# Gathers one expert ahead instead of two, and the last residual additions on GpSimd instead of VectorE, in a mixture-of-experts encoder block

**Profile.** How to read it: one execution, slowest core, us unless ns; L and a number is a source line. 1 busy time by engine, 2 the same in 40 slices (tenths; PEclk the granted TensorE clock), 3 DMA queues, 4 the chain that set the end, 5 groups by cost and what they waited for, 6 DMA issues and landing times. The chain is left out here.

```text
span 3166.2 us, 43951 instructions
## 1 busy us (share of the span) xinstructions
PE 2911.8 (92%) x17902; PEld 2103.5 (66%) x17902; DVE 1772.8 (56%) x2191; ACT 1260.4 (40%) x1386; POOL 353.1 (11%) x252
## 2 busy tenths in 40 slices
PE   8989889889889799999929999999999999999993
PEld 3466466466466688557727777777777777777772
DVE  2147247157156411134577777777777777777765
ACT  2232222222222312003415555555555555555553
POOL 1020020010010000121100101110111111011000
PEclk9999899899899899999959999999999999999997
DMA  9400200200200632444347888888888888888876
GB/s 322 140 1 1 80 1 1 80 1 1 80 1 1 189 107 76 134 129 147 115 170 256 296 284 304 274 299 281 295 286 297 284 299 292 284 299 285 297 274 237
DMA packets 317448, 569.72 MB, mean 180 GB/s; under 512 B 24442, under 2 KB 126730, under 8 KB 316994
## 3 DMA queue, kind: packets, MB, share of 16 engines
q1 hardware_dynamic: 309572, 546.00, 49.7%
q0 software_dynamic: 7680, 20.98, 2.9%
HBM read 519.62 MB, written 47.28 MB: 179 GB/s over the span
## 5 line engine op out<-in xcount | busy, mean ns | idle before, releaser
L1909 DVE TENSOR_TENSOR we_low<-ring,we_high 128x2048 fp32r<-128x2048 f32 x384 | 878.0, 2291 | 365.7 <-ACT we_high L1858 365.5
L1858 ACT ACTIVATE we_high<-ring 128x2048 fp32r<-128x2048 f32 x384 | 735.5, 1917 | 464.1 <-PE ps_ey L1830 280.3
L495 PE MATMUL ps_a<-hT,w_head 128*128 128x512 f32 (+1 forms) x960 | 357.9, 533 | 32.4 <-issue 28.3
L495 PEld LDWEIGHTS ps_a<-hT,w_head 128*128 128x128 f32 x960 | 184.4, 194 | 194.5 <-issue 187.0
L1797 PE MATMUL ps_ep<-ring,xp 128*32 128x256 f32 x4096 | 234.3, 381 | 0.0
L505 PE MATMUL ps_a<-w_head,hT 128*128 128x384 f32 x640 | 217.7, 496 | 0.0
L1828 PE MATMUL ps_ey<-we_high,hidT_high 128*128 128x512 f32 x512 | 206.8, 404 | 0.0
L1772 PE MATMUL ps_eg<-we_high,xs_high 128*128 128x512 f32 x512 | 206.0, 402 | 0.3 <-DVE xs_low L1933 0.3
L1829 PE MATMUL ps_ey<-we_low,hidT_high 128*128 128x512 f32 x512 | 200.1, 391 | 0.0
L1775 PE MATMUL ps_eu<-we_low,xs_high 128*128 128x512 f32 x512 | 200.1, 391 | 0.0
L1777 PE MATMUL ps_eu<-we_high,xs_low 128*128 128x512 f32 x512 | 200.1, 391 | 0.0
(11 more groups left out here) (269 smaller groups left out, 4405.3 us busy)
## 6 DMA issues: line engine op xcount, KB each, us to landing
ring<-in_w_gate SPq DMA_DIRECT2D x256, 512.0 KB, 8.9
ring<-in_w_up SPq DMA_DIRECT2D x256, 512.0 KB, 10.3
ring<-in_w_down SPq DMA_DIRECT2D x256, 512.0 KB, 4.4
w_ring<-in_w_ada SPq DMA_DIRECT2D x24, 1024.0 KB, 10.3
w_head<-in_w_in SPq DMA_DIRECT2D x40, 576.0 KB, 7.6
w_z<-in_w_in SPq DMA_DIRECT2D x16, 512.0 KB, 5.1
sig_dram<-sig SPq DMA_DIRECT2D x16, 512.0 KB, 3.1
sig_g<-sig_dram SPq DMA_DIRECT2D x16, 512.0 KB, 4.0
```

The lines of the kernel that those rows point to most:

```text
L495: mm = pe.matmul(bank[:, 0:m], w[:, c, g], t.hT[:, c, o:o + m], start=(c == 0), stop=(c == KC - 1))
L1858: act.activation(w_high[:, s % SPLIT], t.ring[:, s % RAW], ACT.Copy).then_inc(s_high, 1)
L1909: dve.tensor_tensor(w_low[:, s % SPLIT], t.ring[:, s % RAW], w_high[:, s % SPLIT], ALU.subtract).then_inc(s_low, 1)
```

**Starting point.**

- median of 3 runs: 3169.24 us (3168.31 to 3169.26)
- the profiled execution: 3168.31 us, of which the span of the profile is 3166.2 us
- experts, about 1645 to 3119 us: TensorE 1467 of 1474 us busy, granted clock 1.00
- output phase, 3128 us to the end: DVE 26 us busy, ACT 15 us, TensorE none

**Reference program.**

```python
gate, idx = lax.top_k(aff.T, cap)
xe = t[idx]
a = jnp.einsum('ecd,edf->ecf', xe, w_gate)
u = jnp.einsum('ecd,edf->ecf', xe, w_up)
ye = jnp.einsum('ecf,efd->ecd', jax.nn.silu(a) * u, w_down)
ye = ye * gate[..., None].astype(ye.dtype)
out = jnp.zeros_like(t).at[idx.reshape(-1)].add(ye.reshape(-1, d))
```

**Modification.** GpSimd's loop issues the gather of expert e + 1 in iteration e, where it issued that of e + 2; ahead of the loop stands only the gather of expert 0. And the ten additions of the output phase are made by GpSimd, in a loop of its own that waits for DVE's result of each tile (`s_moe`) and signals SP's store (`s_y`); DVE keeps the variance and the multiplication.

```diff
--- before.py
+++ after.py
@@ -1722,10 +1722,9 @@
             pool.memset(tick[:], 0.0)
             pool.drain()
             gather(0)
-            gather(1)
             for e in range(NE):
-                if e + 2 < NE:
-                    gather(e + 2)
+                if e + 1 < NE:
+                    gather(e + 1)
                 pool.wait_ge(s_oact, e + 1)
                 pool.wait_ge(s_oprompt, e + 1)
                 pool.wait_ge(s_odve, e + 1)
@@ -2023,10 +2022,6 @@
                 dve.drain()
                 dve.reciprocal(v, v).then_inc(s_var, 1)
 
-            def residual(tl):
-                dve.wait_ge(s_moe, tl + 1)
-                dve.tensor_tensor(x1[:, tl], x1[:, tl], moe[:, tl], ALU.add).then_inc(s_y, 1)
-
             variance(0)
             for tl in range(NT):
                 if tl + 1 < NT:
@@ -2034,9 +2029,12 @@
                 dve.wait_ge(s_std, tl + 1)
                 dve.scalar_tensor_tensor(out=moe[:, tl], in0=moe[:, tl], scalar=ss[:, tl:tl + 1],
                                          in1=gate[:, TILE_GROUP[tl]], op0=ALU.mult, op1=ALU.mult).then_inc(s_moe, 1)
-                if tl >= 1:
-                    residual(tl - 1)
-            residual(NT - 1)
+
+        @block.gpsimd
+        def _(pool):
+            for tl in range(NT):
+                pool.wait_ge(s_moe, tl + 1)
+                pool.tensor_tensor(x1[:, tl], x1[:, tl], moe[:, tl], ALU.add).then_inc(s_y, 1)
 
 
 class Tensors:
```

**Forecast.** TensorE was taken to bound the kernel, 92% busy and without a gap in the expert stage. 3168.3 + 277.2 (14 x (17.7 + 2.1)) + 10.7 (tail) = 3456.2, with 0.9 for the median 3457 us; range 3418 to 3498.

**Effect.** Change in run time: +8.6%.

The changed kernel takes 3444.4 us (median; 3437.6 to 3444.8), the kernel before 3169.3 in the same runs: a ratio of 1.086, 95% interval 1.084 to 1.088. The profiled execution took 3441.23 us with a span of 3439.4, against 3168.31 and 3166.2: 273 us more.

The account below looks back on a forecast made before the run.

Parts of the forecast that it names:

- TensorE waits at turn_x of experts 2 to 15, for `rows_p`: Expert stage, L1754: TensorE idles 14 times until the DMA of rows_p lands.
- 17.7 us a wait: Expert stage: TensorE arrives at 2042.33, rows_p lands at 2060.0, so each of 14 waits is 17.7 us, bounds 15.6 to 22.0.
- The rival of the quiet queues: Expert stage: no weight loads issued during the wait, so adds and gather land faster; wait 15.6 us, total 3428; chance 0.10.
- the estimate of 2.3 us for this landing: Gather in the expert stage: the skill's DMA formula has rows_p land after 2.3 us instead of 4.1, sum about 3432 us.
- collision: Rival, expert stage: gather meets the weight ring's refill, lands in 6.7 us, rows_s issue slow; 3518 us; chance 0.09.
- 2.1 us of clock a wait: TensorE behind each wait: matmuls at half rate until the clock returns lose 2.1 us, bounds 1.4 and 2.4.
- the 3 to 5 forecast: TensorE behind each wait: granted clock stays at 0.50 for 3 to 5 us after it.
- Nothing is given back: Expert stage: TensorE has no idle time to catch up with; the opposite rival gave 3180 us, chance 0.02.
- The tail, +10.7 us: Output phase: ten additions moved from DVE to GpSimd cost 10.7 us, bounds 0.3 and 14.8.
- The exclusion: Output phase: GpSimd's addition and DVE's multiplication with two SBUF inputs can't overlap, so their times add.
- The period: Output phase: each tile takes GpSimd's 2.40 us plus the multiplication's 1.27, 3.67 us.
- The sum: Whole kernel: 3168.3 + 277.2 + 10.7 = 3456.2, with 0.9 for the median 3457 us, slower by 9%.

Follow-up runs that it names:

- the run that keeps the clock: Kernel before with only the gathers one expert ahead, plus 70 spare TensorE matmuls ahead of each of the 14 waits: 3406.9 us (1.0752).
- part 2 alone: Kernel before with only the residual additions moved to GpSimd, gathers two ahead as before: 3179.1 us (1.0028).
- the first run with a moved gather: Kernel before with gathers one expert ahead, each placed behind the issue of the adds but before the wait for their landing: 3420.2 us (1.0789).

**Why the prediction was right, point by point.**

- *TensorE waits at turn_x of experts 2 to 15, for `rows_p`.* Held: 14 waits, this releaser, no other new one. The place in the loop is the cause: the wait goes 16.4, 15.8, 12.0, 8.9, none, with what stands ahead of the gather.
- *17.7 us a wait.* 16.6 measured. GpSimd waited 4.8 us for the adds instead of 5.07, the gap between the ticks was 0.34 instead of 0.5, and `rows_p` landed in 3.7 instead of 4.1. The rival of the quiet queues was right in direction, not in size (1.1 us, not 2.1), and the estimate of 2.3 us for this landing that stands with it is not borne out. No collision occurred: the loads run dry some 7 us into the wait. The 6.7 us of that rival were also not of `rows_p`: the earlier trace rows mixes both gathers, and the slowest of its 16 landings before took 4.5 us, the slowest of `rows_s` 6.7.
- *2.1 us of clock a wait.* 2.10 measured behind the waits, 2.2 by difference; the run that keeps the clock gives most of it back. The term was chosen between two rows of 1.4 and 2.4, and single waits cost 1.38 to 2.89, so that it is hit this closely is luck. The clock was back 2.9 to 6.0 us after the first transpose, a little wider than the 3 to 5 forecast.
- *Nothing is given back.* Held: an expert takes 110.2 us on average, from one first transpose to the next, where it took 91.5; wait and clock account for it.
- *The tail, +10.7 us.* +9.8 in the trace, +8.9 by part 2 alone. The exclusion that no row of before showed for this pair is there. The period was forecast 0.16 us too long: the addition takes 2.35 us, not 2.40, and from its end the multiplication held up by it needs 1.1 us, not 1.27.
- *The sum.* 3457 against 3444.4: in the profiled execution the waits came out 15 us shorter and the tail 1 us, the clock 1 us dearer; its time lies 3 us below the changed kernel's median, where 1 was allowed for.
- One thing was thought too simply, without consequence for the sum: that a gather is kept back only by the semaphores it waits for. The drain ahead of it waits for DMAs too. In the changed kernel these have landed by then, but the first run with a moved gather missed its expectation for that.

**What to carry to other kernels.**

A prefetch in an in-order queue is early only if nothing late stands ahead of it: behind the wait for a consumer's output, a gather of 4 us cost 18.5 us an expert, 2 of them in TensorE's clock. To judge such a move, write down what stands ahead of the issue in its queue, when that is released, and when the consumer arrives; a drain ahead of it counted here as a wait for the DMAs in flight. Before work goes from DVE to GpSimd, count the SBUF inputs of what DVE does meanwhile: with two of them the times added up here.

**What the runs showed of the hardware.**

- GpSimd's drain ended only when the DMAs issued ahead of it had landed: 6.0 us from tick to issue with it, 0.24 us without, and the issue behind it came 0.86 to 0.88 us after the landing in all 28 cases.
- After an idle time of 2.58 us TensorE's clock was at 0.50 when the work resumed, and some 3 us of work passed before it was back. Filling 13.7 of 16.4 us of a wait with matmuls gained nothing, filling all but 0.7 gained 1.6 us a wait.
- A GpSimd addition and a DVE operation with two SBUF inputs excluded each other whichever came first (3.29 us for 1.27, 3.26 for 2.35); with one input in PSUM they ran side by side, each at its own rate.
